# Output norm and the second block's first norm as one scale, with the rotation spread over the projection jobs

### What does this kernel compute?

```python
def first_block(x, ...):
    for l in range(DEPTH):
        x = x + 0.5 * swiglu(rmsnorm(x, g_ffn1[l]), ...)
        ...
        x = x + merged @ w_out[l]
        x = x + 0.5 * swiglu(rmsnorm(x, g_ffn2[l]), w_ffn2_gate[l], w_ffn2_up[l], w_ffn2_down[l])
    return rmsnorm(x, g_final)

def second_block(x, mem, positions, ...):
        h = _rms_norm(x, g_mix_pre[l])
        proj = h @ w_in[l]
        aq, ak, av, dqkv, dgate, dalpha, dbeta = jnp.split(proj, IN_SPLITS, axis=-1)
        aq = _rope(aq.reshape(b, s, ATTN_HEADS, ATTN_HEAD_DIM), positions)
        ak = _rope(ak.reshape(b, s, ATTN_KV_HEADS, ATTN_HEAD_DIM), positions)
        attn_o = _window_attention(aq, ak, av, attn_sink[l])
        dn_o = _gated_deltanet(dqkv, dgate, dalpha, dbeta, conv_w[l], ...)
        mix = jnp.concatenate([attn_o, dn_o], axis=-1) @ w_out[l]
        x = x + _rms_norm(mix, g_mix_post[l])
        c = _memory_cross_attention(_rms_norm(x, g_cross_pre[l]), _rms_norm(mem, g_mem[l]), ...)
        ...
```

### Which lines change?

The gain of the first block's last norm is multiplied by g_mix_pre, and x unscaled by any norm goes into the projection. The last residual tiles are squared with the weight g_final, so that one sum of squares gives the scale of both norms together, applied as the results are taken out (the weights are the root of g_final squared plus EPS and the root takes EPS squared, which is the product of the two norms). The key tile is projected first; the angle tables are made before the first result is taken out, and each rotation stands between later jobs. x itself is scaled only in the loop of the output projection, with a sum of plain squares taken during the first chunk of the delta network.

```diff
@@ -80,10 +80,10 @@
 
-LAYER_COLS = {"g_mix": 0, "g_ffn2": 8, "g_next": 16, "b_gate": 24, "subln": 48, "neg_lam": 49, "one_less": 50, "lam_init": 51}
-LC = 52
+LAYER_COLS = {"g_mix": 0, "g_ffn2": 8, "g_next": 16, "b_gate": 24, "subln": 48, "neg_lam": 49, "one_less": 50, "lam_init": 51, "g_square": 52}
+LC = 60
 TAIL = {n: 2 * LC + 8 * i for i, n in enumerate(
-    ["g_first", "g_mix_pre", "g_mix_post", "g_cross_pre", "g_mem", "g_cross_post", "g_ffn_pre", "g_ffn_post"])}
+    ["g_first", "g_mix_pre", "g_mix_post", "g_cross_pre", "g_mem", "g_cross_post", "g_ffn_pre", "g_ffn_post", "g_final"])}
 EXTRA = 2 * LC + 8 * len(TAIL)
@@ -266,13 +267,13 @@
          x_done, tab2_in, rope_full, rope_done, conv_done, conv_silu, rows_step, kq_ready, bc_full, chunk_mm0, chunk_mm1,
-         angles_ready, tables_ready, tab3_in, row_terms, row_exps, chunk_terms0, chunk_terms1,
+         gain_squared, angles_ready, tables_ready, tab3_in, row_terms, row_exps, chunk_terms0, chunk_terms1,
          chunk_dve0, chunk_dve1, chunk_act0, chunk_act1, turned0, turned1, turn_copied0, turn_copied1, dn_full, dn_copied, vm_full, vm_done, inner_loops) = [sem(n) for n in names.split()]
...
         FIRST |= {k: 1 for k in ("q_copied", "vt_done", "sc_free", "tr_copied", "pv_copied",
-                                 "ut_copied", "wb_free", "oT_done", "rope_done", "vm_done")}
-        FIRST |= {"lo0": 2, "lo1": 2, "dn_copied": 2, "rows_copied": 2, "z_act": 2, "y_done": 2}
+                                 "ut_copied", "wb_free", "oT_done", "vm_done")}
+        FIRST |= {"lo0": 2, "lo1": 2, "rope_done": 2, "dn_copied": 2, "rows_copied": 2, "z_act": 2, "y_done": 2}
         JOB = {f"{k}{s}": 1 for k in ("job", "evac") for s in range(2)}
@@ -339,6 +340,7 @@
         STAGES = 17
+        TILE_OF = (AK, AQ, AQ + 1, AQ + 2, AQ + 3, AV, DQ, DQ + 1)
         SOLVE, STATE, OUTPUT = 14, 15, 16
@@ -445,9 +447,9 @@
 
-            def statistic(n=S, squares=acc):
+            def statistic(n=S, squares=acc, bank=7):
                 pe.wait_ge(acc_step, c.next("acc", 8))
-                pe.matmul(ps[7][:, 0:n], ones[:, :], squares[:, 0:n], start=True, stop=True).then_inc(stat_done, c.up("stat"))
+                pe.matmul(ps[bank][:, 0:n], ones[:, :], squares[:, 0:n], start=True, stop=True).then_inc(stat_done, c.up("stat"))
 
@@ -657,17 +659,17 @@
             def second():
-                c.up("u", 8)
-                statistic()
                 ready = (u_ready, c.now("u"))
                 c.up("u", 8)
-                job(0, u_hi, u_lo, ready=ready, stat="tiles")
+                job(0, u_hi, u_lo, ready=ready)
+                statistic()
                 job(1, u_hi, u_lo)
-                with c.loop(pe, 2, PJOB):
-                    job(0, u_hi, u_lo)
-                    job(1, u_hi, u_lo)
-                for s in range(2):
-                    pe.wait_ge(evac[s], c.now(f"evac{s}"))
+                job(0, u_hi, u_lo)
+                pe.wait_ge(tab2_in, 64)
+                for i in range(5):
+                    job((i + 1) % 2, u_hi, u_lo)
+                    pe.wait_ge(rope_done, c.take("rope_done") - 1)
+                    pe.matmul(ps[2 + i % 2][:, :], swap, pt[:, TILE_OF[i]], start=True, stop=True).then_inc(rope_full, c.up("rope_full"))
                 window_attention()
@@ -675,6 +677,7 @@
                 statistic(256, rs_mem)
+                statistic(S, rs_first, 4)
                 pe.wait_ge(u_ready, c.next("u", 8))
@@ -711,12 +714,6 @@
             def window_attention():
-                pe.wait_ge(tab2_in, 64)
-                for i in range(5):
-                    pe.wait_ge(rope_done, c.take("rope_done"))
-                    pe.matmul(ps[2][:, :], swap, pt[:, i], start=True, stop=True).then_inc(rope_full, c.up("rope_full"))
-                    if i in (0, 2):
-                        job(i // 2, u_hi, u_lo)
                 pe.wait_ge(vt_done, c.take("vt_done"))
@@ -951,15 +948,15 @@
 
-            def prepare(k, gain, ready, n=S):
+            def prepare(k, gain, ready, n=S, weight=1.0):
 
                 act.wait_ge(*ready)
-                act.activation(xsq[:, 0:n], tile(x, k, n), ACT.Square).then_inc(square_done, c.up("square"))
+                act.activation(xsq[:, 0:n], tile(x, k, n), ACT.Square, scale=weight).then_inc(square_done, c.up("square"))
                 act.activation(tile(u_hi, k, n), tile(x, k, n), ACT.Copy, scale=gain).then_inc(u_hi_done, c.up("u_hi"))
 
-            def deviation(n=S):
+            def deviation(n=S, eps_column=0):
                 act.wait_ge(stat_done, c.next("stat"))
-                act.activation(std[:, 0:n], ps[7][:, 0:n], ACT.Sqrt, bias=eps[:, 0:1], scale=1.0 / D).then_inc(std_done, c.up("std"))
+                act.activation(std[:, 0:n], ps[7][:, 0:n], ACT.Sqrt, bias=eps[:, eps_column:eps_column + 1], scale=1.0 / D).then_inc(std_done, c.up("std"))
 
@@ -972,8 +969,9 @@
                 c.up(f"job{s}")
-                prepare(k, par[:, ds(k + gain, 1)] if not isinstance(k, int) else par[:, k + gain:k + gain + 1],
-                        (evac[s], c.next(f"evac{s}")))
+                of_tile = lambda at: par[:, ds(k + at, 1)] if not isinstance(k, int) else par[:, k + at:k + at + 1]
+                prepare(k, of_tile(gain), (evac[s], c.next(f"evac{s}")),
+                        weight=of_tile(LAYER_COLS["g_square"]) if gain == LAYER_COLS["g_next"] else 1.0)
 
@@ -1208,14 +1206,15 @@
                 act.dma_start(rows8, rows8_in).then_inc(tab2_in, 16)
-                deviation()
-                for k in range(KT):
-                    prepare_tile(k, "g_mix_pre")
+                c.up("x", KT)
                 pump(1)
-                deviation()
+                deviation(eps_column=2)
                 pump(0)
...
                 skip(1)
+                act.wait_ge(angles_ready, 1)
+                act.activation(cos, T[:, 1], ACT.Sin)
+                act.activation(sin, T[:, 0], ACT.Sin).then_inc(tables_ready, 1)
                 pairs(2)
@@ -1266,9 +1265,6 @@
             def window_attention():
-                act.wait_ge(angles_ready, 1)
-                act.activation(cos, T[:, 1], ACT.Sin)
-                act.activation(sin, T[:, 0], ACT.Sin).then_inc(tables_ready, 1)
                 pump(1)
@@ -1330,6 +1326,7 @@
                 for d, s, stage in lane_stages():
+                    input_act(d, s, stage)
                     memory_act(d, s, stage)
@@ -1349,6 +1346,8 @@
                 act.activation(rs[:, 0:256], ps[7][:, 0:256], ACT.Sqrt, bias=eps[:, 0:1], scale=1.0 / D).then_inc(std_done, c.up("std"))
+                act.wait_ge(stat_done, c.next("stat"))
+                act.activation(rs_first[:, :], ps[4][:, :], ACT.Sqrt, bias=eps[:, 0:1], scale=1.0 / D).then_inc(std_done, c.up("std"))
                 act.wait_ge(row_terms, c.next("terms"))
@@ -1358,6 +1357,12 @@
                 c.up("m", 4)
+
+            def input_act(d, s, stage):
+                if (d, s) == (1, 0) and stage % 2 == 0 and stage < 2 * KT:
+                    act.wait_ge(acc_step, c.now("acc"))
+                    act.activation(rs[:, :], x[:, stage // 2], ACT.Square).then_inc(square_done, c.up("square"))
+                    c.up("acc")
 
@@ -1407,6 +1412,9 @@
                 prepare(k, small[:, TAIL["g_first"] + k:TAIL["g_first"] + k + 1], (x_in_part[k // 2], 16))
+            act.wait_ge(gain_squared, 1)
+            a = LC + LAYER_COLS["g_square"]
+            act.activation(small[:, a:a + 8], small[:, a:a + 8], ACT.Sqrt, bias=eps[:, 0:1])
             act.wait_ge(vec_ready, 1)
@@ -1431,9 +1439,11 @@
             dve.sem_inc(y_done, 2)
-            for free in (vt_done, sc_free, wb_free, oT_done, rope_done, vm_done):
+            for free in (vt_done, sc_free, wb_free, oT_done, vm_done):
                 dve.sem_inc(free, 1)
+            dve.sem_inc(rope_done, 2)
             dve.memset(eps[:, 0:1], EPS)
+            dve.memset(eps[:, 2:3], EPS * EPS)
             dve.memset(eps[:, 1:2], 1e-5).then_inc(par_ready, 1)
@@ -1734,30 +1744,35 @@
 
+            def normed_input(k):
+
+                dve.scalar_tensor_tensor(out=tile(x, k), in0=tile(x, k), scalar=column(TAIL["g_final"], k), in1=rs_first[:, :],
+                                         op0=ALU.mult, op1=ALU.mult).then_inc(x_done, c.up("x"))
+
             def keep_with_squares(at):
 
+                if not at:
+                    step(dve.reciprocal(rs_first[:, :], rs_first[:, :]))
                 step(dve.memset(acc, 0.0))
-                with c.loop(dve, 4, {**JOB, "square": 2, "acc": 2}) as i:
+                with c.loop(dve, 4, {**JOB, "square": 2, "acc": 2, "x": 0 if at else 2}) as i:
                     for s in range(2):
+                        if not at:
+                            normed_input(i * 2 + s)
                         dve.wait_ge(job_done[s], c.next(f"job{s}"))
...
 
+                angles()
                 reciprocal_rms()
-                for k in range(KT):
```

(70 more changed lines are left out.)

### Where does the old version spend its time?

One profiled execution on the slowest core, in us unless ns is written; L12 is line 12 of the kernel. 1 busy time (PEld: TensorE's weight loads), 2 busy tenths in 40 slices (PEclk: granted clock), 3 DMA queues, 4 the chain that ended last, 5 costly groups with the idle time before them and its releaser, 6 DMA issues.

```text
span 3738.3 us, 50030 instructions
## 1 busy us (share of the span) xinstructions
PE 3511.4 (94%) x16516; PEld 2872.7 (77%) x16516; DVE 1597.6 (43%) x2302; ACT 1380.8 (37%) x2387; POOL 1481.7 (40%) x1124
## 2 busy tenths in 40 slices
PE   8999998999999999999989999998897987889997
PEld 6888885778888888878757888886677886558886
DVE  4223525644322432244275442324786665243224
ACT  4223323644322432242346342324463233233222
POOL 4445431354444554454213544444220024224443
PEclk9999998999999999999989999999998998989998
DMA  3223321222222222232112322222120012113222
GB/s 113 98 98 101 116 73 38 69 96 95 96 97 100 97 101 99 97 122 95 57 44 73 107 94 97 96 95 90 51 74 9 10 40 90 45 51 100 97 95 90
DMA packets 87302, 309.08 MB, mean 83 GB/s; under 512 B 9823, under 2 KB 11873, under 8 KB 87060
## 3 DMA queue, kind: packets, MB, share of 16 engines
q1 hardware_dynamic: 82512, 297.96, 23.8%
q10 hardware_dynamic: 4676, 9.62, 0.9%
HBM read 305.36 MB, written 2.17 MB: 82 GB/s over the span
## 4 chain that ended last, share of the span: by engine, by line
PE 88%; DVE 7%; ACT 2%; issue 2%; ACTq 0%; DMA 0%; POOL 0%; DVEq 0%; POOLq 0%; SPq 0%
PE ps L436 26%; PE ps L438 25%; PE ps L437 25%; PE ps L846 1%; PE ps L586 1%; PE ps L855 1%; PE ps L609 1%; PE ps L849 1%; PE ps L916 1%; PE ps L599 1%; PE ps L524 0%; PE ps L755 0%; PE ps L901 0%; DVE x L1733 0%; PE ps L734 0%
## 5 line engine op out<-in xcount | busy, mean ns | idle before, releaser
L401 POOL TENSOR_TENSOR w_lo<-raw,w_hi 128x512 fp32r<-128x512 f32 x1120 | 1481.5, 1328 | 2227.5 <-ACT w_hi L946 1754.3
L436 PE MATMUL ps<-u_hi,w_hi 128*128 128x512 f32 (+1 forms) x2990 | 1177.1, 394 | 36.2 <-DVE u_lo L1722 16.4
L437 PE MATMUL ps<-u_hi,w_lo 128*128 128x512 f32 (+1 forms) x2990 | 1158.0, 387 | 0.0
L438 PE MATMUL ps<-u_lo,w_hi 128*128 128x512 f32 (+1 forms) x2990 | 1157.7, 387 | 0.0
L436 PEld LDWEIGHTS ps<-u_hi,w_hi 128*128 128x128 f32 x2990 | 568.1, 190 | 165.1 <-issue 36.2
L437 PEld LDWEIGHTS ps<-u_hi,w_lo 128*128 128x128 f32 x2990 | 568.0, 190 | 115.4 <-issue 5.8
L438 PEld LDWEIGHTS ps<-u_lo,w_hi 128*128 128x128 f32 x2990 | 567.3, 190 | 114.4
L948 ACT ACTIVATE w_hi<-raw 128x512 fp32r<-128x512 f32 x560 | 352.4, 629 | 764.9 <-PE ps L438 764.3
L436 PE MATMUL ps<-m_hi,w_hi 128*128 128x512 f32 x1344 | 529.5, 394 | 14.9 <-DVE m_lo L1467 11.9
L946 ACT ACTIVATE w_hi<-raw 128x512 fp32r<-128x512 f32 x560 | 350.9, 627 | 514.6 <-PE ps L438 475.3
L437 PE MATMUL ps<-m_hi,w_lo 128*128 128x512 f32 x1344 | 524.9, 391 | 0.0
(11 more groups left out here) (410 smaller groups left out, 2772.7 us busy)
## 6 DMA issues: line engine op xcount, KB each, us to landing
raw<-jobs SPq DMA_DIRECT2D x560, 512.0 KB, 3.3
tab<-vec_dram ACTq DMA_DIRECT2D x8, 448.0 KB, 5.1
x<-x_in SPq DMA_DIRECT2D x4, 512.0 KB, 7.2
out<-x SPq DMA_DIRECT2D x8, 256.0 KB, 2.0
tab<-dft_in ACTq DMA_DIRECT2D x2, 901.0 KB, 4.7
tab<-chunk_in ACTq DMA_DIRECT2D x1, 1024.0 KB, 4.9
tab<-mem_in ACTq DMA_DIRECT2D x4, 256.0 KB, 3.0
tab<-vec_dram ACTq DMA_DIRECT2D x4, 128.0 KB, 7.2
```

The costliest lines, as they stand in the source:

```text
L401: pool.tensor_tensor(w_lo[:, s, w], raw[:, s, w], w_hi[:, s, w].bitcast(F32), ALU.subtract).then_inc(lo_done[s], 1)
L436: pe.matmul(ps[bank][:, 0:n], w_hi[:, s, w], hi[:, k, 0:n], start=k == ks[0], stop=False)
L437: pe.matmul(ps[bank][:, 0:n], w_lo[:, s, w], hi[:, k, 0:n], start=False, stop=False)
L438: last = pe.matmul(ps[bank][:, 0:n], w_hi[:, s, w], lo[:, k, 0:n], start=False, stop=k == ks[-1])
```

### What were the times without the change?

| What | Before |
| --- | --- |
| Time, median of 3 (range) | 3734.37 us (3733.26 to 3742.38) |
| Profiled execution: own time, span | 3740.04 us, 3738.3 us |
| TensorE busy, weight loads, VectorE, ScalarE, GpSimd | 3511.4, 2872.7, 1597.6, 1380.8, 1481.7 us |
| Chain that ended last, share by engine | PE 88%, DVE 7%, ACT 2%, issue 2% |
| TensorE in 2600 to 2626 us: matmuls, busy, clock | 112, 25.43 us of 26.00 us, 1.00 |
| TensorE in 2578 to 2600 us: busy, clock | 17.44 us of 22.00 us, 0.76 |
| TensorE in 2626 to 2656 us: busy, clock | 19.36 us of 30.00 us, 0.83 |

### What was expected?

The prediction took TensorE to bound the kernel, at 0.227 us per matmul wherever jobs follow each other. Its terms, 25 - 3 - 4 = 18 us, gave 3716 us, range 3706 to 3725 us, with chance 0.87 of faster.

### Faster or slower?

About level: a run takes 0.45% less time than it did.

The changed kernel takes 3719.11 us, the median of five runs (3716.92 to 3721.20), against 3737.66 us for five runs of the kernel before (3733.26 to 3742.38). The ratio is 0.9955 with a 95% interval of 0.9942 to 0.9968: faster by 0.45%, or 18.6 us. The profiled execution took 3716.92 us with a span of 3715.1 us and a mean granted clock of 0.969 (before 3738.3 us and 0.967).

The account below looks back on a forecast made before the run.

Parts of the forecast that it names:

- The stretch: Start of the second block to the first scores of window attention: scores near 2633 us, 25 us earlier, stall included.
- a tail of 4 us for the last rotation: End of the stretch, ahead of the first scores: about 4 us for the last rotation.
- One stall ahead of the third job: Second block's start: third job waits for VectorE to empty the first bank, 6 us, plus 3 us of lowered clock.
- Setup: ScalarE loads tables for a root and the exponential, 1.28 us each: about 3 us lost ahead of the first statistic.
- The delta network: VectorE gets eight additions of 0.7 us where it idles only 0.24 us between operations: about 4 us lost.
- The output projection: Second reciprocal and scaling of x lie here, hidden by a job of 5.5 us.

### Why was the prediction right in the total, and where its terms were off?

**The main cause.** The kernel is 18.6 us faster because TensorE waits far less at the start of the second block, for the norms and for the rotations. The stretch from the last residual tile of the first block to the first attention scores fell from 86.9 to 62.0 us. The first projection works on x unscaled by any norm, so its first matmul starts 0.23 us after the first block's last one instead of 11.5 us, and its first job takes 5.4 us instead of 15.0 us, without eight square matmuls and at full clock. With only this part of the change (angles and rotations in their old place) the stretch was 68.2 us and the kernel took 3726.91 us against 3738.83 us before. The other part is the rotation spread over the jobs: with only that part, and the angles behind the first two results, the stretch was 73.4 us and the kernel took 3724.88 us. In the stretch the norm part is the larger, 18.7 us against 13.5 us. In the time of the kernel the two are not told apart: the intervals of their ratios, 0.9961 to 0.9989 and 0.9950 to 0.9977, overlap, and the norm part also carries the longer setup.

**The stretch: forecast 25 us shorter, measured 24.9 us.** The forecast added up eight jobs of 24 matmuls, the five permutation matmuls of the rotations, one matmul for the sum of squares, a tail of 4 us for the last rotation and one stall, and that sum held: the tail was 3.8 us (2631.1 to 2634.9 us).

**One stall ahead of the third job: forecast 6 us and 3 us of low clock, measured 6.7 us and about 2.6 us.** The reason was also right: the angle tables of the rotation are made ahead of the reciprocal that the first result needs. With the angles moved behind the first two results the wait was 0.34 us, the clock stayed at 1.00 up to the last rotation, the stretch took 53.2 us and the kernel 3710.66 us. So as built, the change gives back 8.9 of 33.7 us. The size is in part luck. The angles started at 2578.3 us and not near 2577 us, and took 8.8 us and not the 6.6 us of the old place, so the first result was out some 3 us later than forecast; but the third job was also ready later, at 2584.5 us and not 2583 us. Part of the longer angles is GpSimd, which from 2580.31 us on converts weights for 3.01 us: the first two of three equal VectorE operations took 1.67 us there, the third, when GpSimd had ended, 0.70 us. The Trainium skill, "SBUF — State Buffer", section "SBUF: two separate sides", calls the port pair of the two engines an exclusive lock and not a split of bandwidth, for VectorE operations with two SBUF inputs against a GpSimd operation that reads SBUF; the trace agrees, with 1.67 us against 0.70 us.

**Setup: forecast 3 us slower, measured 2.6 us at the first result, 3.6 us at the first norm of the mixer stage.** ScalarE loads one table for the root of eight columns of squared gains and another for the exponential, 1.28 us each. Without the root the first result came at 33.95 us instead of 36.30 us. The Trainium skill, "ScalarE: Activation LUTs", section "What ACT_TABLE_LOAD costs", gives 1283 ns for the load, which the trace confirms, and 1380 ns of drain on top; here the next activation starts 0.02 us after a load that itself began 0.01 us after the root, so no drain shows, and the measurement decides: 2.9 us for both loads and the root.

**The delta network: forecast 4 us slower, measured none within 1 us. This is the term that was mis-sized.** The network is computed in four chunks by two lanes whose stages alternate, and VectorE got seven additions of 0.68 us and one copy of 0.42 us in the first chunk. The prediction compared an addition of 0.7 us with an idle time of 0.24 us in front of one VectorE operation and took the difference as lost, eight times. The first chunk of the second lane, from its mask to that of the next chunk, took 53.24 us before and 53.27 us after; from its first to its last chunk mask it took 165.0 and 165.1 us, and the period of two stages of both lanes kept its 4.60 us. In the other four kernels the time from first to last mask was 165.6 us (without the additions) to 166.7 us (with them), so a cost of up to 1 us is not excluded. The next operation of the other lane had 0.64 us of idle in front of it, and had 0.36 us left: the slack of the whole cycle counts, not that of one place, and in that cycle TensorE is the engine with none, busy for 9.20 of 9.20 us.

**The output projection: forecast hidden, and hidden.** The second reciprocal took 3.34 us and most scalings of x 1.78 us, but from the first result taken out to the reciprocal of the next norm it took 46.2 us after and 46.0 us before.

**The total.** In the traces the terms are -24.9 us for the stretch, +3.6 us for setup at the first norm of the mixer stage and nothing for the rest, -21.3 us. The two profiled spans differ by 23.2 us: the two mixer stages, whose code is the same, took 2.3 us less in the trace after, and the part from the scores to the norm behind the output projection 473.3 us instead of 472.4 us. The medians differ by 18.6 us, with a 95% interval of 12 to 22 us; the forecast was 18 us. That these agree to a microsecond is partly chance: the interval does not tell 18 us from 21.3 us, without the mis-sized term (4 us that did not come) the forecast would have been 22 us, and where the 2.7 us between terms and medians went is not shown. The forecast of 3716 us started from a median of 3734.37 us (three runs); with five runs it was 3737.66 us.

### What carries over to other kernels?

A norm whose scale factors out of a product can be applied when results are taken out, and two norms in a row still give one scale: the second one's sum of squares is a weighted sum of the squares of the first one's input. The gain here was the idle time of the matmul engine between the two stages with the squares and the low clock behind it, and what stands in front of the first result on the engine that applies the scale must be only what that result needs. To price an operation added to an interleaved pipeline, compare the period of the cycle with the busy time of its slowest engine, and not one gap with one duration.

### What was not expected of the hardware?

The six traces, one of each kernel, differ by some microseconds where all six kernels have the same code. The time from the root ahead of each mixer stage to the root behind it (first layer, second layer): 550.4 and 548.1 us in the kernel before, 549.7 and 546.5 us in the changed one, 546.5 and 548.0 us with the norm part alone, 551.2 and 544.8 us with the rotation alone, 552.5 and 548.1 us with the angles late, 549.7 and 553.5 us without the setup root. The feed-forward stages between them (two in a row) took 725.0 to 725.2 us in all six. So the two mixer stages alone spread over 8.8 us in sum (1094.5 to 1103.2 us), half of what the whole change brings; which wait in them varies was not looked for. A later part spreads too: between the second and the third norm behind the output projection four of the kernels took 153.2 to 153.4 us, the one with the angles late 150.6 us and the one without the setup root 147.7 us. Whether the runs of one kernel differ in the same places is not shown, as each kernel has one trace.

A wait of 6.7 us on TensorE cost about 2.6 us more behind it: the first twelve matmuls took 5.28 us, most of them 0.43 us apart, and from then on they came every 0.23 us, while with a wait of 0.34 us in the same stretch the granted clock stayed at 1.00 up to the last rotation.
